# Filling a gate matrix with adding DMAs from GpSimd instead of one-hot matmuls on TensorE

## The edit

The one-hot tiles, the transposes and the `spread` matmuls go, with the copies and stores of their results. ScalarE stores zeros over `gd_d` in eight DMAs of 2 MB, in rows of 512 bytes, during an earlier stage (that of the branch gates). VectorE computes in each of the four steps of `select` the address of each gate. GpSimd then issues 256 indirect DMAs (4 steps x 4 groups of 128 partitions x 16 picks), each adding 128 single values of 4 bytes into `gd_d`; before each batch of 32 it waits for all those before. The row gathers are issued between them: one after every 10 adds in the first two steps, one after every 4 in the last two. Stage V waits for all 256.

```diff
-TURN_U, GROUP_U, GROUPS = 46, 52, NP // 4
+PACE = (10, 10, 4, 4)
...
+            sp.wait_ge(gates_added, 16 * 4 * TOPK * STEPS)
             for c in range(2):
-                sp.wait_ge(gd_stored[c], 16 * (NP // 64))
                 sp.wait_ge(act_stored[c], 16 * (CHUNK // 2))
...
-            for part, table in enumerate((a["u_rows"], a["v_rows"])):
-                for j in range(SLOTS):
-                    m = part * SLOTS + j
-                    if part == 0 and j % TOPK == 0:
-                        pool.wait_ge(idx_set, j // TOPK + 1)
-                    if m >= ROWS:
-                        pool.wait_ge(row_used, m - ROWS + 1)
-                    pool.indirect_dma_start(
-                        out=rows[:, m % ROWS, :], out_offset=None, in_=table,
-                        in_offset=bass.IndirectOffsetOnAxis(ap=idx[:, j:j + 1], axis=0)
-                    ).then_inc(row_loaded[m % ROWS], 16)
+            rows_asked = 0
+
+            def ask_row():
+
+                nonlocal rows_asked
+                part, j = divmod(rows_asked, SLOTS)
+                if part == 0 and j % TOPK == 0:
+                    pool.wait_ge(idx_set, j // TOPK + 1)
+                if rows_asked >= ROWS:
+                    pool.wait_ge(row_used, rows_asked - ROWS + 1)
+                pool.indirect_dma_start(
+                    out=rows[:, rows_asked % ROWS, :], out_offset=None, in_=(a["u_rows"], a["v_rows"])[part],
+                    in_offset=bass.IndirectOffsetOnAxis(ap=idx[:, j:j + 1], axis=0)
+                ).then_inc(row_loaded[rows_asked % ROWS], 16)
+                rows_asked += 1
+
+            gate_rows = gd_d.rearrange("b p (n o) -> (b p n) o", o=1)
+
+            def add_gates(step, group, k):
+
+                pool.indirect_dma_start(
+                    out=gate_rows, out_offset=bass.IndirectOffsetOnAxis(ap=g_at[:, step, group, k:k + 1], axis=0),
+                    in_=R[:, 2, group, step, k:k + 1], in_offset=None, compute_op=ALU.add).then_inc(gates_added, 16)
+
+            pool.wait_ge(gates_zeroed, 16 * (NP // 32))
+            for j in range(ROWS):
+                ask_row()
+            for step in range(STEPS):
+                pool.wait_ge(r_done, step + 1)
+                for head in range(2):
+                    done = (2 * step + head) * 2 * TOPK
+                    if done:
+                        pool.wait_ge(gates_added, 16 * done)
+                    for n in range(2 * TOPK):
+                        add_gates(step, 2 * (n // TOPK) + head, n % TOPK)
+                        if n % PACE[step] == PACE[step] - 1:
+                            ask_row()
+            while rows_asked < 2 * SLOTS:
+                ask_row()
 
...
             for k in range(2 * G + 2):
+                act.dma_start(gd_d[k].rearrange("p (c n) -> p c n", n=P), strided(zeros[:, :], 0, [[0, PK * 32 // P], [1, P]])
+                              ).then_inc(gates_zeroed, 16)
...
-            def gate_hot(m):
-
-                if m == 0:
-                    act.wait_ge(t_set, 1)
-                act.wait_ge(hot_used, m + 1)
-                for t in range(2, 4):
-                    tok = slice(4 * m + t, 4 * m + t + 1)
-                    A(hot[:, m % 2, 1, t, :], iota[:], ACT.Abs, bias=T[:, 1, tok], scale=-1.0)
-                act.drain()
-                for t in range(2, 4):
-                    tok = slice(4 * m + t, 4 * m + t + 1)
-                    last = A(hot[:, m % 2, 1, t, :], hot[:, m % 2, 1, t, :], ACT.Relu, bias=T[:, 2, tok],
-                             scale=minus_g[:, tok])
-                last.then_inc(hot_gated, 1)
-
-            def keep_group(m):
-
-                half = m // 8 % 2
-                if m % 8 == 0 and m >= 16:
-                    act.wait_ge(gd_stored[half], 16 * (m // 16))
-                act.wait_ge(hot_used, m + 3)
-                out = strided(gd[:, half, :, :], 4 * (m % 8), [[1, 4], [32, PK]])
-                act.copy(out, ps[:, 2 + m % 2, :].rearrange("p (t i) -> p t i", t=4)).then_inc(g_spread, 1)
-                if m % 8 == 7:
-                    act.wait_ge(g_spread, m + 3)
-                    act.dma_start(gd_d[m // 8], gd[:, half].rearrange("p i t -> p (i t)")).then_inc(gd_stored[half], 16)
-
...
+                STT(out=g_atf[:], in0=R[:, 0, 0:4, step, :], scalar=float(PK), in1=R[:, 1, 0:4, step, :],
+                    op0=ALU.mult, op1=ALU.add)
+                dve.drain()
+                for c in range(NP // P):
+                    TS(g_atf[:, 2 * c:2 * c + 2], g_atf[:, 2 * c:2 * c + 2], 32.0, token_at[:, c:c + 1],
+                       ALU.mult, ALU.add)
+                dve.drain()
+                dve.tensor_copy(g_at[:, step], g_atf[:])
                 dve.wait_ge(t_exped, step + 1)
...
-            def set_tokens():
-
-                dve.wait_ge(r_turned, 1)
-                for t in range(2):
-                    dve.tensor_copy(T[:, :, t * P:(t + 1) * P],
-                                    ps[:, 4 + t, 0:3 * P].rearrange("p (k n) -> p k n", k=3))
-                dve.drain()
-                TS(minus_g[:], T[:, 2, :], -1.0, None, ALU.mult).then_inc(t_set, 1)
-
-            def set_hot(m):
-
-                dve.wait_ge(hot_used, m + 1)
-                TT(hot[:, m % 2, 0], strided(iota[:, :], 0, [[0, 4], [1, PK]]),
-                   strided(T[:, 0, 4 * m:4 * m + 4], 0, [[1, 4], [0, PK]]), ALU.is_equal)
-                for t in range(2):
-                    tok = slice(4 * m + t, 4 * m + t + 1)
-                    last = TS(hot[:, m % 2, 1, t, :], iota[:], T[:, 1, tok], T[:, 2, tok], ALU.is_equal, ALU.mult)
-                last.then_inc(hot_set, 1)
-
...
-            def turn_slots():
-
-                pe.wait_ge(r_done, STEPS)
-                for t in range(2):
-                    for kind in range(3):
-                        last = pe.transpose(ps[:, 4 + t, kind * P:(kind + 1) * P],
-                                            R[:, kind, 2 * t:2 * t + 2, :, :].rearrange("p h s k -> p (h s k)"),
-                                            ident[:])
-                last.then_inc(r_turned, 1)
-
-            def spread(m):
-
-                pe.wait_ge(hot_set, m + 1)
-                pe.wait_ge(hot_gated, m + 1)
-                pe.wait_ge(g_spread, m + 1)
-                for t in range(4):
-                    last = pe.matmul(ps[:, 2 + m % 2, t * PK:(t + 1) * PK], hot[:, m % 2, 0, t, :],
-                                     hot[:, m % 2, 1, t, :], start=True, stop=True)
-                last.then_inc(hot_used, 1)
-
             for k in range(P):
                 project(Place(U0 + 2 * k), Place(U_T + k), k % 2, xs_hi, xs_lo, NP)
                 if k == 2:
                     score(2)
                 if k == 14:
                     score(3)
-                if k == TURN_U:
-                    turn_slots()
-                if group_at(k - 1) is not None:
-                    spread(group_at(k - 1))
-
-            pe.wait_ge(g_spread, GROUPS + 2)
+
+            pe.wait_ge(t_read, STEPS)
...
-    a["iota"] = c(np.broadcast_to(np.arange(P, dtype=np.float32), (P, P)))
+    tokens = np.arange(NP)
+    a["token_at"] = c((tokens // 32 * (P * PK * 32) + tokens % 32).reshape(NP // P, P).T.astype(np.float32))
```

More of the change, by code:

```diff
@@ L84, in due @@
     return range(begin + (k - first) * n // tiles, begin + (k - first + 1) * n // tiles)
-def group_at(k):
-    return k - GROUP_U if GROUP_U <= k < GROUP_U + GROUPS else None
 NORM_G = 12
@@ L175, in build @@
         ident = sb("ident", [P, P])
-        iota = sb("iota", [P, P])
+        zeros = sb("zeros", [P, P])
         iota16 = sb("iota16", [P, TOPK])
+        token_at = sb("token_at", [P, NP // P])
         slope = sb("slope", [P, G * HG])
@@ L289, in build @@
         gelu_st = over("gelu_st", 61440, [P, 2, 2, NP])
-        minus_g = over("minus_g", 65536, [P, NP])
         rows = over("rows", 69120, [P, ROWS, D])
@@ L299, in build @@
         idxf = over("idxf", 114944, [P, SLOTS])
-        T = over("T", 115200, [P, 3, NP])
-        gd = over("gd", 20480, [P, 2, PK, 32])
-        hot = over("hot", 53248, [P, 2, 2, 4, PK])
+        g_at = over("g_at", 115200, [P, STEPS, 4, TOPK], U32)
+        g_atf = over("g_atf", 116224, [P, 4, TOPK])
         actc = over("actc", 20480, [P, 2, CHUNK, NP])
@@ L374, in build @@
             sem("dots_gelu"), sem("sample_done"), sem("upper_moved"))
-        r_turned, t_set, hot_set, hot_gated, hot_used, g_spread = (
-            sem("r_turned"), sem("t_set"), sem("hot_set"), sem("hot_gated"), sem("hot_used"), sem("g_spread"))
-        gd_stored = [sem("gd_stored0"), sem("gd_stored1")]
+        gates_zeroed, gates_added = sem("gates_zeroed"), sem("gates_added")
         chunk_loaded = [sem("chunk_loaded0"), sem("chunk_loaded1")]
@@ L564, in _ @@
         def _(pool):
-            for dst, name in ((ident, "ident"), (iota, "iota"), (iota16, "iota16"), (slope, "slope")):
```

(12 more changed lines are left out.)

## What the kernel has to compute

```python
def peer_ffn(xn, w_q, k1, k2, wu, wv):
    ...
        cidx = (i1[..., :, None] * PEER_NKEYS + i2[..., None, :]).reshape(...)
        sv, si = lax.top_k(cand, PEER_TOPK)
        eidx = jnp.take_along_axis(cidx, si, axis=-1)
        gate = jax.nn.softmax(sv, axis=-1)
        act = jax.nn.gelu(jnp.einsum('td,thkd->thk', xb, wu[eidx]).astype(jnp.float32))
        coef = (gate * act).astype(xb.dtype)
        return jnp.einsum('thk,thkd->td', coef, wv[eidx])
```

## Where the time went without the edit

| | |
|---|---|
| median of 3 runs | 2970.61 us (2969.28 to 2972.84) |
| profiled execution | 2971.63 us, span 2970.1 us |
| mean granted TensorE clock | 0.993 of full speed |
| busy share of the span | PE 98%, VectorE 68%, ScalarE 46%, GpSimd 8% |
| chain of waits that ended last | PE 94%, DMA 2%, VectorE 2%, ScalarE 1% |
| DMA | 855 MB, mean 288 GB/s |

### Its profile

The page is one execution under the profiler, slowest core; times in us unless marked ns, Lnnn a source line. Parts: engine busy times, 40 slices in busy tenths (PEclk is TensorE's granted clock), DMA queues, the critical chain, the costliest instruction groups (busy, mean ns, idle before and its releaser), DMA issues.

```text
span 2970.1 us, 53749 instructions
## 1 busy us (share of the span) xinstructions
PE 2917.3 (98%) x20940; PEld 2722.5 (92%) x20940; DVE 2022.6 (68%) x2981; ACT 1377.0 (46%) x1861; POOL 244.8 (8%) x277
## 2 busy tenths in 40 slices
PE   8999999999899999999999999999999999999999
PEld 7999999979788899989999999999999888888887
DVE  6638888764233356555799967777755778777875
ACT  5443333653333233343344447777753444444443
POOL 0000000010000011000111111111100111111110
PEclk9999999999999999999999999999999999999999
DMA  6678785468779978767877878888888999999994
GB/s 247 237 269 297 271 287 175 133 241 282 248 274 358 339 293 310 256 233 246 300 280 277 294 283 302 319 313 320 330 295 284 345 354 341 352 352 336 348 343 150
DMA packets 227480, 855.01 MB, mean 288 GB/s; under 512 B 24608, under 2 KB 47152, under 8 KB 205520
## 3 DMA queue, kind: packets, MB, share of 16 engines
q1 hardware_dynamic: 183200, 564.47, 53.1%
q0 software_dynamic: 26368, 245.00, 22.4%
q10 hardware_dynamic: 17712, 42.78, 3.8%
HBM read 800.44 MB, written 139.26 MB: 316 GB/s over the span
## 4 chain that ended last, share of the span: by engine, by line
PE 94%; DMA 2%; DVE 2%; ACT 1%; issue 0%; DVEq 0%; SPq 0%; ACTq 0%
PE ps L1738 21%; PE ps L1740 21%; PE ps L1739 21%; PE ps L2268 8%; PE ps L2267 8%; PE ps L2266 8%; PE ps L2231 2%; DMA raw<-in_w_gate_oproj 1%; PE ps L1929 1%; DMA raw<-in_w_memk 1%; DMA kv<-in_k_units 1%; PE ps L1924 1%; DVE w_lo L1040 1%; ACT w_hi L690 0%; PE ps L2042 0%
## 5 line engine op out<-in xcount | busy, mean ns | idle before, releaser
L1738 PE MATMUL ps<-xs_hi,w_hi 128*128 128x320 f32 (+1 forms) x4416 | 1329.5, 301 | 5.9 <-DVE xs_lo L1518 4.4
L1740 PE MATMUL ps<-xs_hi,w_lo 128*128 128x320 f32 (+1 forms) x4416 | 1313.6, 297 | 0.0
L1739 PE MATMUL ps<-xs_lo,w_hi 128*128 128x320 f32 (+1 forms) x4416 | 1313.6, 297 | 0.0
L1040 DVE TENSOR_TENSOR w_lo<-raw,w_hi 128x1024 fp32r<-128x1024 f32 x612 | 747.1, 1223 | 659.3 <-ACT w_hi L690 653.4
L690 ACT ACTIVATE w_hi<-raw 128x1024 fp32r<-128x1024 f32 x612 | 647.2, 1059 | 1057.1 <-PE ps L1740 976.5
L1738 PEld LDWEIGHTS ps<-xs_hi,w_hi 128*128 128x128 f32 x4416 | 840.1, 190 | 26.5 <-issue 22.6
L1739 PEld LDWEIGHTS ps<-xs_lo,w_hi 128*128 128x128 f32 x4416 | 840.3, 190 | 0.6 <-issue 0.2
L1740 PEld LDWEIGHTS ps<-xs_hi,w_lo 128*128 128x128 f32 x4416 | 839.9, 190 | 0.0
L2268 PE MATMUL ps<-w_hi,cf_lo 128*128 128x512 f32 x1024 | 403.5, 394 | 0.0
L2267 PE MATMUL ps<-w_lo,cf_hi 128*128 128x512 f32 x1024 | 401.4, 392 | 0.0
L2266 PE MATMUL ps<-w_hi,cf_hi 128*128 128x512 f32 x1024 | 397.5, 388 | 0.0
(11 more groups left out here) (322 smaller groups left out, 2423.9 us busy)
## 6 DMA issues: line engine op xcount, KB each, us to landing
raw<-in_w_u SPq DMA_DIRECT2D x256, 512.0 KB, 4.8
raw<-in_w_gate_oproj SPq DMA_DIRECT2D x136, 512.0 KB, 6.0
raw<-in_w_v SPq DMA_DIRECT2D x132, 512.0 KB, 6.8
raw_more<-in_w_v SPq DMA_DIRECT2D x124, 512.0 KB, 5.6
raw<-in_w_proj SPq DMA_DIRECT2D x120, 512.0 KB, 5.0
o_sw_k<-in_sw_k POOLq DMA_DIRECT2D x32, 1020.0 KB, 7.6
o_sw_v<-in_sw_v POOLq DMA_DIRECT2D x32, 1020.0 KB, 7.2
kv<-in_k_units SPq DMA_DIRECT2D x104, 256.0 KB, 6.3
```

What stands on the lines that cost most here:

```text
L1040: TT(w_lo[:, s, :], raw[:, s, :], w_hi[:, s, :].bitcast(F32), ALU.subtract).then_inc(lo_done, 1)
L1738: pe.matmul(out, a_hi, b_hi, start=start, stop=False)
L1739: pe.matmul(out, a_hi, b_lo, start=False, stop=False)
L1740: return pe.matmul(out, a_lo, b_hi, start=False, stop=stop)
```

## On the chip

The kernel now needs 3.9% more time.

| | before | after |
|---|---|---|
| median | 2971.07 us (2969.28 to 2972.84, 4 runs) | 3086.11 us (3081.96 to 3097.36, 4 runs) |
| ratio, 95% interval | | 1.0394 (1.0381 to 1.0406), slower |
| profiled execution, span | 2971.63 us, 2970.1 us | 3088.85 us, 3087.3 us |
| mean granted TensorE clock | 0.993 | 0.97 |

The account below looks back on a forecast made before the run. TensorE was taken to bound the kernel where the change acts. From 2970.6 us, 58 us saved and 12 us lost to late rows gave about 2925 us, with 2908 to 2968 us as the range.

Parts of the forecast that it names:

- the path of the loss: In the selection: GpSimd falls behind with row gathers, weight splits queue behind VectorE's waiting dot products, TensorE may lose 10 to 15 us.
- Saving on TensorE, 58 us: Stage U: 64 groups of spread matmuls at 0.89 us each, 57 us, plus about 1 us of transposes, all go.
- Price of one add, 1.5 us: On GpSimd: each indirect add about 1.5 us, as three back-to-back indirect DMAs; 256 take about 390 us.
- the 12 dot products of the prediction's sum: First two steps: rows every 16.5 us, taken every 12.8; over about 12 dot products GpSimd falls some 45 us behind.
- What lateness does to the end, 10 to 15 us: In the selection: some 45 us behind, about 20 us covered by early start and buffers; TensorE may lose 10 to 15.
- The prediction's case for slower: Selection: adds over 2.2 us each by slow read-modify-write packets on queues 0.79 busy; about 3010 us; chance of slower 0.15.
- Zeros that cost nothing: The zeros' stores go out in a stage with spare DMA time and cost nothing.

## Review

### Why the prediction was wrong

The prediction was 2925 us, with 2908 to 2968 us as the range; 3086.1 us was measured. It had the path of the loss (late rows, dot products, weight splits, TensorE) and not its size. The main cause of the outcome: GpSimd needs 2.27 us for each adding DMA, ten of them stand between two row gathers, and so the rows for VectorE's dot products come late (189.3 us of waits); VectorE's splitting of weights stands behind those dot products in its order, and TensorE waits for it (120.0 us, 10.7 before) and then runs matmuls at half its clock for a while. Without the 256 adds the kernel took 2941.8 us, so they cost 144 us. The step that failed is the price of one add, put at 1.5 us, which was 2.27 us, and with it the 10 to 15 us that TensorE was to lose by late rows, which were 149 us.

Point by point:

- **Saving on TensorE, 58 us: right.** It was read from tiles that start 6.65 us apart with a group of spread matmuls and need 5.76 us without. From the first row gather to the first of the 512-column matmuls of stage V the kernel before took 803.0 us (1458.2 to 2261.2) and the one without adds 745.6 us (1470.1 to 2215.7), TensorE being busy throughout in both: 57.4 us less. With the last two points below the account of the two profiled executions closes: -57.4 + 11.9 + 13.5 = -32.0 us, where the spans are 2970.1 and 2938.2 us. With the adds the same stretch took 894.7 us, 149.1 more.
- **Price of one add, 1.5 us: the term that was mis-sized.** It was taken from three row gathers issued one behind the other. With plain writes at the same addresses one cost 1.75 us, with adds 2.27 us; the floor of one issue was 0.94 us for a gather, 0.96 for a write and 1.55 for an add. A row was then asked for every 25 us, where 16.5 were reckoned and 12.8 needed. Over the 12 dot products of the prediction's sum this puts GpSimd some 146 us behind instead of 45.
- **What lateness does to the end, 10 to 15 us: too small as well.** The prediction's case for slower said 3010 us at more than 2.2 us for an add. Its condition came true, but not by its reason, slow packets on full DMA queues; and its own numbers, 12 rows late by 11 us each and 20 us covered, give about 3025 us. It counted late rows only in the selection, where VectorE did wait 107.6 us for rows and TensorE stood 84 us. But 81.7 us of row waits came after 1800 us (TensorE stood 26 us there): with four adds and a gather a row comes every 10 us or so, and there VectorE takes one every 9 us. And it left out the clock: behind a gap of 5.70 us, matmuls of 256 columns started 0.21 us apart instead of 0.12. Against the kernel without adds TensorE lost 107 us in waits and 42 us in slower matmuls.
- **Zeros that cost nothing: wrong, about 12 us.** They go out 10 us apart on average, 2 MB each in rows of 512 bytes. The DMA share between 560 and 630 us rose from 0.48 to 1.05, ScalarE stood 9.74 us in the issue of one small store, and TensorE was busy 62 of 70 us, where it had been busy all 70. The first row gather then started 12 us later than before (1470.08 against 1458.18 us). Moved into stage U, with the adds gone, they cost 19 us there in the profiled execution (764.7 us instead of 745.6 from the first row gather to the 512-column matmuls; TensorE busy 386.6 of 400 us from 1800 us on, 400 with the zeros early), and the kernel took 2945.7 against 2941.8 us. So it is not the place. Nor is it the bytes: the kernel before stored as many in stage U, with 31744 packets fewer, and TensorE lost nothing there.
- **Stage V, of which the sum has nothing: 13.5 us.** The last section has it; the cause is open.

Why the DMA engines are not the cause: a row took 7.5 us from issue to landing with the adds and 7.7 in the kernel before (medians). With pairs of memsets that take 3.01 us in the adds' place there are no packets of adds at all, and the kernel took 3272 us. By the time that GpSimd spends between two gathers on each of the 256 places, the four kernels of that order line up: none 2942 us, 1.75 us 2979, 2.27 us 3086, 3.01 us 3272. And with all adds kept but a row asked for after every four instead of ten, TensorE was busy 338 of 340 us in the selection (256 with the change as it stands) and the time fell to 3007 us; with the dot products spread over ten more tiles besides, to 2983 us (some 16 us of what is left are stage V waiting behind the last adds). What makes the issue of an add dear, 1.55 us against 0.96 for the same DMA without adding, is not shown. The Trainium skill (DMA: Bandwidth & Descriptors, SWDGE vs HWDGE vs iDMA) says that for a DMA issued by GpSimd a software loop on it computes each descriptor. That a write with 32 packets is cheaper than an add with 144 fits this, but a row gather has 144 packets too and took 0.94 us at the least, so their number alone is not the price.

### What to carry to other kernels

When work moves to an engine that is idle 90% of the time, ask what else that engine feeds and in which order, not whether the work fits: the price of one new instruction times the number that stand between two old ones must stay below the period at which the consumer takes the old ones. Price an indirect adding DMA by itself, since a gather of as many indices took 1.5 us and an add 2.27 us. And where an in-order engine serves both a side job and the weights of TensorE, each late input of the side job can stop TensorE, and may be paid again in its clock. The order in which the old and the new work is issued was worth 103 of the 144 us here.

### What the runs showed of the hardware that was not expected

Stage V ran slower in all seven kernels that have the change or a part of it (716.1 or 716.2 us each), with no waits and at a granted clock of 1.00. The first of its three matmuls, kernel before and kernel after (ns least, median, most; first and last start):

```profile
L2266 PE MATMUL ps<-w_hi,cf_hi x1024: 387/388/476, 2261.2 to 2963.8; 128*128 128x512 f32 x171
```

```profile
L2215 PE MATMUL ps<-w_hi,cf_hi x1024: 393/396/484, 2364.8 to 3080.9; 128*128 128x512 f32 x171
```

From first to last it is 702.6 us before and 716.1 us after, and 716.2 us without adds, where the gates are all zero; so neither the data nor the adds make the 13.5 us. The start-to-start time of one matmul of 512 columns is 0.229 us against 0.233 us. The matmuls and their order in stage V are the same in the source. The change also puts a tile of 8 bytes per partition before others in the on-chip memory, which moves them; whether that is the cause was not tried, and it stays open.

An add of 128 single values took GpSimd 1.55 us at the least but 2.4 us and more at times. The trace of the kernel after shows beside what. The 63 adds during which VectorE ran nothing took 1.55 to 1.58 us, and so did 17 beside a dot product of rows alone; 59 beside a weight split (L1028) alone took 1.93 us on average and up to 2.58, and 32 beside a split and a dot product 2.61 us. So much of the distance between 1.55 + 0.30 = 1.85 us and the 2.27 us that an add cost comes in the company of the weight splits. No run took the splits away, so that they are the cause is not shown.
